# Four joints of a two-layer trunk kernel, reordered tile by tile: merge into the output projection, last return, first norm, last expert

**Profiler page.** The page is one execution under the profiler, slowest core; times in us unless marked ns, Lnnn a source line. Parts: engine busy times, 40 slices in busy tenths (PEclk is TensorE's granted clock), DMA queues, the critical chain, the costliest instruction groups (busy, mean ns, idle before and its releaser), DMA issues. The chain is left out here.

```text
span 2528.2 us, 33441 instructions
## 1 busy us (share of the span) xinstructions
PE 2381.8 (94%) x11530; PEld 1871.3 (74%) x11531; DVE 2059.4 (81%) x2712; ACT 1286.4 (51%) x1810; POOL 8.2 (0%) x16
## 2 busy tenths in 40 slices
PE   5799888999999999999999998899999999899997
PEld 1488645888888876788777885588888887777876
DVE  1499545889888885899989985598888889689998
ACT  2344244443443434788776444444434443578876
POOL 0000000000000000000000000000000000000000
PEclk9899999999999999999999999899999999999999
DMA  9988677876767768799887867387676676289985
GB/s 379 388 305 292 234 291 283 316 250 234 257 236 256 252 206 329 296 361 371 321 298 256 294 236 278 126 313 257 234 257 251 241 258 209 106 309 362 367 315 227
DMA packets 116754, 698.52 MB, mean 276 GB/s; under 512 B 24880, under 2 KB 30928, under 8 KB 33808
## 3 DMA queue, kind: packets, MB, share of 16 engines
q1 hardware_dynamic: 115888, 695.61, 75.5%
q10 hardware_dynamic: 736, 1.11, 0.1%
HBM read 692.16 MB, written 4.52 MB: 276 GB/s over the span
## 5 line engine op out<-in xcount | busy, mean ns | idle before, releaser
L610 ACT ACTIVATE high_w<-raw_w 128x1024 fp32r<-128x1024 f32 x900 | 936.9, 1054 | 760.9 <-PE bank L1727 651.1
L1033 DVE TENSOR_TENSOR low_w<-raw_w,high_w 128x1024 fp32r<-128x1024 f32 x900 | 1071.3, 1211 | 106.4 <-ACT high_w L610 99.3
L1725 PE MATMUL bank<-high_w,in_high 128*128 128x512 f32 (+1 forms) x1600 | 621.0, 388 | 13.0 <-DVE low_w L1033 9.7
L1727 PE MATMUL bank<-high_w,in_low 128*128 128x512 f32 (+1 forms) x1600 | 618.1, 386 | 0.0
L1726 PE MATMUL bank<-low_w,in_high 128*128 128x512 f32 (+1 forms) x1600 | 618.1, 386 | 0.0
L1725 PEld LDWEIGHTS bank<-high_w,in_high 128*128 128x128 f32 x1600 | 301.8, 189 | 84.5 <-issue 18.6
L1062 DVE SCALAR_TENSOR_TENSOR gate_mod_acc<-gate_mod_w,cond,gate_mod_acc 128x512 f32<-128x512 f32 x480 | 339.5, 749 | 23.3 <-issue 2.3
L1727 PEld LDWEIGHTS bank<-high_w,in_low 128*128 128x128 f32 x1600 | 302.0, 189 | 61.3
L1726 PEld LDWEIGHTS bank<-low_w,in_high 128*128 128x128 f32 x1600 | 302.1, 189 | 60.0
L2165 PE MATMUL bank<-high_w,win_high 128*128 128x512 f32 x512 | 204.4, 399 | 5.9 <-DVE win_low L1570 2.7
L2167 PE MATMUL bank<-high_w,win_low 128*128 128x512 f32 x512 | 200.3, 391 | 0.0
(11 more groups left out here) (259 smaller groups left out, 2496.5 us busy)
## 6 DMA issues: line engine op xcount, KB each, us to landing
raw_w<-in_w_gate SPq DMA_DIRECT2D x128, 1024.0 KB, 5.0
raw_w<-in_w_exp_gate_up SPq DMA_DIRECT2D x128, 1024.0 KB, 6.4
mod_w<-in_w_mod SPq DMA_DIRECT2D x92, 1024.0 KB, 7.9
raw_w<-in_w_in SPq DMA_DIRECT2D x64, 1024.0 KB, 6.6
gate_mod_w<-in_w_mod SPq DMA_DIRECT2D x64, 1024.0 KB, 7.4
raw_w<-in_w_exp_down SPq DMA_DIRECT2D x64, 1024.0 KB, 5.9
in_mod_w<-in_w_mod SPq DMA_DIRECT2D x36, 1024.0 KB, 7.7
raw_w<-in_w_branch SPq DMA_DIRECT2D x32, 1024.0 KB, 7.0
```

The lines of the kernel that those rows point to most:

```text
L610: act.activation(high_w[:, part, ks, 0:width], raw_w[:, slot, ks, 0:width], ACT.Copy).then_inc(high_ready, 1)
L1033: dve.tensor_tensor(low_w[:, part, ks, 0:width], raw_w[:, slot, ks, 0:width], high_w[:, part, ks, 0:width].bitcast(F32), ALU.subtract).the ...
L1725: pe.matmul(out, highs[:, kk, t, :], high_w[:, part, k, 0:width], start=start, stop=False)
L1727: done = pe.matmul(out, lows[:, kk, t, :], high_w[:, part, k, 0:width], start=False, stop=stop)
```

**Old kernel.**

| | before |
|---|---|
| time, median of 3 runs | 2528.95 us (2527.21 to 2532.96) |
| profiled execution, its own time / its span | 2530.09 us / 2528.2 us |
| TensorE matmul (PE) busy | 2381.8 us, 94% |
| VectorE (DVE) busy | 2059.4 us, 81% |
| ScalarE (ACT) busy | 1286.4 us, 51% |
| HBM read, mean rate | 692.16 MB, 276 GB/s |
| mean granted TensorE clock | 0.981 |

**Task.**

```python
def merge_branches(h, outs, w_branch, w_gate, b_gate, w_out):
    b, L = h.shape[:2]
    br = jnp.stack([o.reshape(b, L, BR_W) for o in outs], axis=2)
    proj = jnp.einsum('blnc,ncd->blnd', br, w_branch)
    gate = jax.nn.sigmoid(h @ w_gate + b_gate).reshape(b, L, N_BRANCH, D_MODEL)
    return jnp.einsum('blnd,blnd->bld', gate, proj) @ w_out
...
def layer(x, cond, lp, lam_init, cache, rope):
    sh1, sc1, g1, sh2, sc2, g2 = modulation(cond, lp['w_mod'], lp['b_mod'])
    h = rmsnorm(x, lp['norm1_g']) * (1 + sc1) + sh1
    a_q, a_k, a_v, b_q, b_k, b_v, c_q, c_k, c_v, f = project_in(h, lp['w_in'])
    ...
    x = x + g1 * merge_branches(h, (o_a, o_b, o_c, o_f), lp['w_branch'], lp['w_gate'], lp['b_gate'], lp['w_out'])
    h2 = rmsnorm(x, lp['norm2_g']) * (1 + sc2) + sh2
    x = x + g2 * hier_moe(h2, lp['w_rg'], lp['b_rg'], lp['w_re'], lp['b_re'], lp['w_eg'], lp['w_eu'], lp['w_ed'])
    return x, ctx
...
    hid = jax.nn.silu(jnp.einsum('td,edf->tef', t, w_eg)) * jnp.einsum('td,edf->tef', t, w_eu)
    out = jnp.einsum('tef,efd->td', hid * combine[:, :, None].astype(hid.dtype), w_ed)
```

**Patch.** Merge: VectorE multiplies and adds the last branch tile by tile and signals the first tile alone; TensorE transposes the tiles one by one and runs the first `w_out` chunk with the tile as the outer loop (`tile_chunk`), the row turn between the tiles. Last return: the sorted values are passed on tile by tile, the back products of the first tile are signalled alone, and scale, add and squares go tile by tile. First norm of layer 1: the first unit of `w_in` is split before the norm (ScalarE before the last squares, VectorE half after the last add and half while GpSimd takes the root), and in the first quarter the second tile is modulated by VectorE. Last expert: its hidden values are copied behind the splits of the second pair of down units, in place of ahead of them.

```diff
@@ ScalarE @@
+                    if l and g == 0 and t:
+                        act.wait_ge(rest_full, l)
+                        act.activation(in_high[:, 0:KB, t, :], full[:, t, :].rearrange("p (k n) -> p k n", n=P), ACT.Copy).then_inc(norm_high, 1)
+                        continue
                     for k in range(KB):
...
-                            split_high()
+                            if l and at.first and h == 0 and j == 0:
+                                pass_unit()
+                            else:
+                                split_high()
...
                     for t in range(TILES):
-                        done = act.activation(sorted_high[:, t, :], banks[2 * pair + t][:, :], ACT.Copy)
-                    done.then_inc(out_sorted_high, 1)
+                        act.activation(sorted_high[:, t, :], banks[2 * pair + t][:, :], ACT.Copy).then_inc(out_sorted_high, 1)
...
                             split_high()
                             split_high()
+                            if at.first and h == 0 and g == 1:
+                                hid_copy.bank = 1
+                                hid_copy(NE - 1)
                             if h or g or not at.first:
                                 sorted_out((first_pair + g + 1) % 2, 2)
                             else:
                                 at.next("sorted_out")
                                 gate_values((first_pair + 1) % 2, 2)
-                                hid_copy.bank = 1
-                                hid_copy(NE - 1)
...
-                for part in range(3):
+                for part in range(2):
                     act.wait_ge(added, NCH * l + NCH - 2 + part)
                     sum_squares(part)
+                if l + 1 < DEPTH:
+                    split_ahead()
+                act.wait_ge(tile_back_added, l + 1)
+                tile_squares(2, 0, square)
+                act.wait_ge(added, NCH * l + NCH)
+                tile_squares(2, 1, square)
@@ VectorE @@
                 if l:
-                    root_mean_square()
+                    root_mean_square(False)
+                    split_ahead(1)
+                    dve.wait_ge(root_ready, 2 * l + 1)
                     dve.drain()
                     scale_quarters(l, 0, KB).then_inc(scales_ready, KB)
-                    scaled_quarters()
+                    scaled_quarters(range(2))
+                    dve.wait_ge(quarter_turned, 2 * KB * l + 2)
+                    for k in range(KB):
+                        done = dve.tensor_scalar(full[:, 1, k * P:(k + 1) * P], turn_banks[1][:, k * P:(k + 1) * P],
+                                                 scale_t[:, k, 1:2], mod[:, l, k, 1:2], ALU.mult, ALU.add)
+                    done.then_inc(rest_full, 1)
+                    dve.drain()
+                    low_quarter(l, 0)
+                    scaled_quarters(range(2, KB))
...
-                merge(proj_pair(3), 3, NCH - 1, 2)
+                at.next("chunk")
+                dve.drain()
+                dve.wait_ge(chunk_read, at.next("chunk"))
+                dve.wait_ge(unit_used, (at.done("unit") - 2) * HALVES)
+                for t in range(TILES):
+                    dve.tensor_tensor(prod[:, t, :], banks[2 * proj_pair(3) + t][:, :], sig[:, t, :], ALU.mult)
+                    dve.drain()
+                    dve.tensor_tensor(merged[:, t, :], merged[:, t, :], prod[:, t, :], ALU.add).then_inc(chunk_read if t else merged_tile, 1)
+                merged_rest()
                 dense_copy(dense_row[:, :], mod_bank)
-                merged_rest()
...
                             split_low()
                             split_low()
+                            if at.first and h == 0 and g == 1:
+                                hid_rest(NE - 1, 1)
                             if h or g or not at.first:
                                 sorted_rest((first_pair + g + 1) % 2)
                             else:
                                 at.next("sorted_rest")
                                 hidden((first_pair + 1) % 2, NE - 1)
-                                hid_rest(NE - 1, 1)
...
-                add_back(NCH - 1, back_banks[1])
+                for t in range(TILES):
+                    dve.drain()
+                    if t == 0:
+                        dve.wait_ge(tile_back, l + 1)
+                    else:
+                        dve.wait_ge(out_back, at.next("add_back") * GROUP_N + GROUP_N)
+                    cols = slice((NCH - 1) * COLS, NCH * COLS)
+                    dve.tensor_tensor(prod[:, t, :], back_banks[1][t][:, :], gate_row[:, t, cols], ALU.mult)
+                    dve.drain()
+                    dve.tensor_tensor(x[:, t, cols], x[:, t, cols], prod[:, t, :], ALU.add).then_inc(added if t else tile_back_added, 1)
+                if l + 1 < DEPTH:
+                    split_ahead(0)
@@ TensorE @@
+                def tile_chunk(between, ends=None):
...
+                    for t in range(TILES):
+                        out = banks[2 * pair + t][:, :]
+                        for k in range(KB):
+                            if t == 0 and k % HALF == 0:
+                                pe.wait_ge(low_ready[slot], u * HALVES + k // HALF + 1)
+                            pe.matmul(out, merged_t_high[:, k, t, :], high_w[:, part, k, :], start=k == 0, stop=False)
+                            pe.matmul(out, merged_t_high[:, k, t, :], low_w[:, part, k, :], start=False, stop=False)
+                            done = pe.matmul(out, merged_t_low[:, k, t, :], high_w[:, part, k, :], start=False, stop=k == KB - 1)
+                            if t and k % HALF == HALF - 1:
+                                done.then_inc(unit_used, 1)
+                        if t == 0:
+                            if ends is not None:
+                                done.then_inc(ends, 1)
+                            between()
+
+                def merged_ends():
+                    dense_turn(mod_bank, dense_row)
+                    pe.wait_ge(merged_low, at.done("merged"))
+                pe.wait_ge(merged_low, at.done("merged") - 1)
+                tile_chunk(merged_ends)
+                for m in range(1, NCH):
+                    chunk(merged_t_high, merged_t_low, 0, KB)
```

More of the change, by code:

```diff
@@ L305, in trunk @@
         mod_used, mod_copied, mod_turned, mod_stored = sem("mod_used"), sem("mod_copied"), sem("mod_turned"), sem("mod_stored")
+        tile_back, tile_back_added, rest_full, merged_tile = sem("tile_back"), sem("tile_back_added"), sem("rest_full"), sem("merged_tile")
         hid_turned, hid_high_ready, hid_stored = sem("hid_turned"), sem("hid_high_ready"), sem("hid_stored")
@@ L642, in _, with tile_squares @@
             mods_done.units = UPC * FIRST
+            def tile_squares(part, t, dst):
+                cols = slice((part + 1) * COLS if part else 0, (part + 2) * COLS)
+                act.activation(dst[:, t, cols], x[:, t, cols], ACT.Square, accum_out=parts_sq[:, t, part:part + 1]).then_inc(squares, 1)
             def sum_squares(part):
-                cols = slice((part + 1) * COLS if part else 0, (part + 2) * COLS)
                 for t in range(TILES):
-                    act.activation(square[:, t, cols], x[:, t, cols], ACT.Square, accum_out=parts_sq[:, t, part:part + 1]).then_inc(squares, 1)
+                    tile_squares(part, t, square)
             def modulate_quarter(l, g):
@@ L1036, in split_low, with split_ahead @@
                         beside(h)
-            def split_ahead():
+            def split_ahead(*halves):
                 slot, part, u = at.parity("unit", RAW_SLOTS), at.parity("unit", SPLIT_SLOTS), at.done("unit")
-                for h in range(HALVES):
+                for h in halves:
                     dve.wait_ge(high_ready, u * HALVES + h + 1)
@@ L1111, in mod_step, with root_mean_square @@
                         mod_copy()
-            def root_mean_square():
+            def root_mean_square(wait=True):
                 n = at.next("norm")
@@ L1119, in root_mean_square @@
                 dve.tensor_scalar(sum_sq, sum_sq, 1.0 / D, EPS, ALU.mult, ALU.add).then_inc(mean_ready, 1)
-                dve.wait_ge(root_ready, n + 1)
+                if wait:
+                    dve.wait_ge(root_ready, n + 1)
             def scale_quarters(l, g, n):
@@ L1126, in scale_quarters, with scaled_quarters @@
                                                 gains[:, 2 * l, ks].unsqueeze(2).broadcast_to([P, n * KB, 2]), ALU.add, ALU.mult)
-            def scaled_quarters():
-                for g in range(KB):
+            def scaled_quarters(quarters=range(KB)):
+                for g in quarters:
                     for t in range(TILES):
@@ L1217, in w_in_pair @@
                             continue
-                        if l and at.first and d < 2:
-                            low_quarter(l, 2 * d)
-                        split_low(beside=products)
```

(52 more changed lines are left out.)

**After the run.** The kernel now needs 0.71% less time.

The changed kernel took 2514.92 us (median of 5 runs, 2508.62 to 2518.81) against 2531.44 us before (5 runs, 2527.21 to 2533.54): a ratio of 0.9929, with a 95% interval from 0.9913 to 0.9945, some 18 us (14 to 22); the two medians alone lie 16.5 us apart. The median before rests on two more executions than the 2528.95 us that the prediction started from. The profiled execution of the changed kernel is the slowest of its five, 2518.81 us with a span of 2517.0 us; its span lies 11.2 us under that of before.

What follows compares the result with a forecast made beforehand. TensorE, busy 94% of the span, was taken as the bound, with VectorE over 90% busy limiting the down stage's gain; 7 + 3 + 2.5 + 0.4, about 13 us, gave 2516 us, between 2510 and 2523.

Steps and rivals of the forecast that it cites:

- The last expert: Down stage, each layer: hidden copy behind the splits recovers VectorE's idle 3.40 us, about 3.5 us a layer, 7 us.
- The merge: Last merge, each layer: first transpose about 1.1 us earlier, TensorE starts near 2150.5, not 2151.96; 1.5 us a layer, 3 us.
- The layer boundary: Between layers, once: early split and shared modulation let products start near 1328.5, not 1331.08; 2.5 us.
- The end: End of program: last gain multiplication keeps VectorE occupied, so the tiled return gives only about 0.4 us.
- The feared give-back: Copy starves first down chunks' return, early split delays squares and norm; VectorE 10 us behind, 2535 us; chance of slower 0.02.

**Why the prediction was right, and which terms were not.**

The forecast was 2516 us, 13 us less than the 2528.95 us known then, and the kernel took 2514.92 us against 2531.44 before. **The main cause of the gain is that TensorE's stop at the last expert of each layer is gone.** With only that joint changed, the kernel took 2522.94 us against 2534.08 (ratio 0.995, 0.9933 to 0.9966); with everything else changed and that joint as before, 2526.97 us (0.9976, 0.9963 to 0.9989). Before, both ScalarE and VectorE handled the last expert's hidden values, which can't be there until TensorE has turned (transposed) them, ahead of the splits of the next weights (rounding to a high part on ScalarE, subtraction for the low part on VectorE), which had all their inputs; so TensorE stood 2.89 us for the low part of a unit of weights, and its next product came 3.49 us after the turn began. With the splits first, it comes after 0.35 us. Changing one stream didn't do: with ScalarE's order alone changed, VectorE stood 3.91 us for the same copy, TensorE still waited 3.05 us, and the time was 2534.67 us against 2531.74.

The parts below are measured in traces that are matched product by product (the kernels issue the same TensorE products), one execution of each kernel. That the forecast's four terms add up to 12.9 us and the joints in the traces to 13.0 is partly luck: the last expert gave more than forecast, the merge and the end less.

- **The last expert, forecast at 3.5 us a layer: the mechanism right, the size argued wrongly.** The step was to count VectorE's idle time, 3.40 us, in place of TensorE's 4.6, because the down stage keeps VectorE over 90% busy. VectorE is indeed 98% busy there (93.34 of 95 us), but TensorE is 99% busy beside it (94.46 us) and waits for its low parts only 1.1 us in all once the stop is gone, and nothing was given back: the 400 products behind the joint in layer 0 took 93.01 us before and with this joint alone changed. What the joint gave is TensorE's own two terms: 3.13 us of standing in each layer, and 1.6 us where the clock fell after the stop. In five traces with the stop in place, the first 28 products behind it took 8.1 us where the granted clock was 0.50 (1.2 GHz) for part of them, and 6.48 us where it stayed at 1.00: slow in 3 of 5 in layer 0 and in 5 of 5 in layer 1. In the two traces without the stop, and in the one where 11 products that nobody reads filled it, they took 6.48 us each time. So the joint is worth 7.9 us in the profiled pair and up to 9.5 us, against 7 forecast. That the clock's share is in the time as well was not shown: with those 11 products in the stop, the kernel took 2535.42 us against 2531.74.
- **The merge, forecast at 1.5 us a layer:** 1.17 us in each layer of the matched traces. The transposes started 1.04 us sooner after the first multiplication, near the 1.1 us argued. The rest was read wrongly: the first product before waited for the low parts of both tiles, not of the first one (the second ended at 2151.90, the product began at 2151.96), and now waits for the first tile's alone. So it came 1.67 us sooner after the first multiplication (3.64 us, 5.31 before). But the sum left out that the row turn (four transposes of another value), which had run in the stop, now stands between the two tiles; it takes 0.35 us of this back.
- **The layer boundary, forecast at 2.5 us:** 2.67 us in the matched traces, by two errors that cancelled. The second half of the early split was to delay the scaling by some 0.3 us, as if GpSimd took the norm's root undisturbed; in fact the root took 1.60 us in place of 0.70 beside that split, and the first `w_in` product came at 1329.81 and not at 1328.5 (0.60 us of that is the whole joint starting later in that execution: the last sorted copy at 1314.53, 1313.93 before). Against that, fewer products behind the norm ran 0.43 us apart: some 4 in place of some 8, at 0.2 us each. That count is partly chance: it was 4, 6 and 8 in the three traces with this joint changed, and 7 to 10 in the five without; the gain in the three is 2.4 to 2.7 us against the kernel before.
- **The end, forecast at 0.4 us:** 0.14 us. VectorE's last gain multiplication (1.29 us) stands between the last add and the norm, as argued, and the tiled adds cost two more steps.
- **The feared give-back didn't come:** VectorE was to fall behind by 10 us, for 2535 us (10 us more than 2528.95 give that only if the gains of the merge and the end are kept, which wasn't said). The 400 products behind the last expert took no longer, and neither did the 20 behind the merge's stretch (4.56 us, 4.55 before), though with the tile as the outer loop the first unit is released later.

The matched joints make 13.0 us in the profiled pair and 14.6 us where the clock falls in layer 0 too; the measured ratio, 0.9929, stands for 14 to 22 us. What exceeds the joints is not traced to a part. The times of the 52 further executions of the kernel before go with their mean granted clock (0.972 to 0.982), some 1.3 us for each 0.001 by a straight line. Set to the same clock by that line, an estimate, the whole change gains 16.4 us, the last expert alone 8.6 and all the rest without it 5.2. The 5 executions of the changed kernel and the 6 with the last expert alone had mean clocks 0.002 to 0.003 higher than those 52. Whether removing stops raises the clock elsewhere, or these small sets drew lucky executions, stays open; in the profiled pair the clock is lower after the change, 0.976 against 0.981, in the slowest execution of the changed kernel.

**What to carry to other kernels.**

Where in-order engines prepare a stage's weights and also handle the last stage's late values, put the late value's handling behind the preparation whose inputs are ready, and do so on every engine of the chain: on ScalarE alone it gained nothing here (VectorE alone was not run). An engine that is 98% busy beside another that is 99% busy wasn't the bound here, since hardly anyone waited for it; price a stop by the engine whose wait ends last, plus what its clock does in the products after it. Parts worth 0.1% don't show in a few executions that differ by up to 0.7% among themselves; traces matched product by product show them, to a tenth of a microsecond at the merge and the end. At the layer boundary five traces of the same code differ by 0.6 us, so there one trace is not enough.

**What the runs showed of the hardware.**

GpSimd's root at the boundary (two values of each of 128 partitions, both inputs in SBUF) took 0.69 to 0.70 us alone and 1.60 us when VectorE had begun a 1.22 us subtraction of two SBUF operands 0.17 us earlier; it ended 0.55 us after that subtraction. That was so in three traces of three with the split beside it, and in none of the five others. The Trainium skill, in "SBUF — State Buffer", section "SBUF: two separate sides", says that VectorE and GpSimd share a port pair that is locked for a whole instruction, also when a VectorE operation has two SBUF inputs and the GpSimd operation reads SBUF; the 1.60 us agree with it. A run with the split moved out of the root's way was not made.

TensorE's clock fell to 1.2 GHz (granted 0.50) after a stop of 2.89 to 3.05 us in 8 of 10 cases, and stayed at 2.4 GHz in the same place in 2 of 2 when 11 products that nobody reads left some 0.35 us of the stop. The two levels are those that the Trainium skill names in "TensorE: Matmul & The Clock Gate", section "What's actually happening"; the granted clock of 0.50 and 1.00 agrees. In stretches that no edit touched the clock's falls differed between executions: the 550 products of layer 1's attention took from 98.6 us (23.9 us of it at a granted clock of 0.50) to 105.8 us (37.6 us of it) in the eight traces.
